# Reversed keys of the second chunk, and one weight tile for both chunks' left keys in the level products of a gated linear attention

## What was changed

The keys of the second chunk are held in reversed order of time: a copy `keys_back` (in the room of `pooled`) at level 0, and reversed in every `k_level` after it. In each block the left and right halves of the reversed chunk have changed places, so the second chunk's left keys lie where the first chunk has its right keys. `pack_keys` copies them into the first chunk's tile over those right keys, and one stationary tile of 128 then holds the left keys of both chunks; it is multiplied by the 128 right queries of both chunks. The masks of the levels are now 128 columns wide, with the reversed pattern for the second chunk; they have a room of their own in `late`, and are loaded on ScalarE's queue after the history branch. The values of the second chunk's tokens are reversed once, by a product with a reversed identity (`back`). `reach_keys` and `keep_keys` work on the two chunks separately. Level 0 keeps its eight products.

```
+            def turn_keys():
+                act.wait_ge(k_ready, HEADS)
+                last = keys[:, :, XW - 1:XW]
+                p, heads, one_apart = [list(d) for d in last.ap]
+                A.copy(keys_back[:, :, :], bass.AP(last.tensor, last.offset, [p, heads, [-1, P]])).then_inc(keys_right, 1)
+
+            def pack_keys(l):
+                act.wait_ge(keys_right, l + 2)
+                if l == 0:
+                    act.wait_ge(scores_done, 1)
+                A.copy(first_chunk(k_level[l], l, 1), second_chunk(l, l, 0)).then_inc(keys_packed, 1)

             def keep_keys(l):
                 act.wait_ge(keys_left, l)
-                act.wait_ge(keys_right, l)
-                A.copy(blocks(k_level[l + 1], l)[1], blocks(k_level[l], l)[1]).then_inc(keys_right, 1)
+                act.wait_ge(keys_right, l + 1)
+                own.mark(A.copy(first_chunk(k_level[l + 1], l, 1), first_chunk(k_level[l], l, 1)))
+                A.copy(second_chunk(l, l + 1, 1), second_chunk(l, l, 1)).then_inc(keys_right, 1)
+                own.settle()

             def reach_keys(l):
...
-                    dve.wait_ge(keys_right, l)
-                v.tensor_tensor(blocks(k_level[l + 1], l)[0], blocks(k_level[l], l)[0], siblings(own_decays(l), l)[1],
+                    dve.wait_ge(keys_right, l + 1)
+                own.mark(v.tensor_tensor(first_chunk(k_level[l + 1], l, 0), first_chunk(k_level[l], l, 0),
+                                         later_decays(l, 0), ALU.mult))
+                if l == 0:
+                    dve.wait_ge(keys_right, 1)
+                v.tensor_tensor(second_chunk(l, l + 1, 0), second_chunk(l, l, 0), later_decays(l, 1),
                                 ALU.mult).then_inc(keys_left, 1)
+                own.settle()

             # TensorE, level_products(n), n > 0
+                pe.wait_ge(keys_packed, l + 1)
                 for h in range(HEADS):
-                    for w in range(2):
-                        moving = query[:, h, CHUNK[w]].rearrange("p (n t) -> p n t", t=2 * half)[:, :, half:]
-                        out = level_scores(n)[:, 2 * h + w, :].rearrange("p (n t) -> p n t", t=half)
-                        last = mm(out, k_level[l][:, h, w * P:(w + 1) * P], moving, True, True)
+                    moving = query[:, h, SMALL:M].rearrange("p (n t) -> p n t", t=2 * half)[:, :, half:]
+                    out = level_scores(n)[:, h, :].rearrange("p (n t) -> p n t", t=half)
+                    last = mm(out, k_level[l][:, h, 0:P], moving, True, True)

             # TensorE, before the last query projection
                 if g == 3:
+                    pe.wait_ge(v_taken, 4)
+                    mm(ps[:, B_V[3], :], back, v_tok[:, 1, :], True, True).then_inc(v_done, 1)

             # ScalarE, before the history branch
+            act.wait_ge(v_done, 5)
+            A.copy(v_tok[:, 1, :], ps[:, B_V[3], :]).then_inc(v_taken, 1)

             # ScalarE, after the history branch
             act.dma_start(s_in[:, :, :], state_rec).then_inc(state_loaded, 16)
+            act.dma_start(masks_raw, tables[:, C_MASK:C_END]).then_inc(state_loaded, 16)
...
+            turn_keys()
             keep_keys(0)
             take_query(0)
...
             take_history(0)
             take_history(1)
+            pack_keys(0)
             hi(16)
+            pack_keys(1)
             take_gate(2)
             hi(17)
+            pack_keys(2)
             take_gate(3)
...
             tokens(0)
+            pack_keys(3)
             hi(21)
+            pack_keys(4)
             tokens(1)
+            pack_keys(5)
             hi(22, 23)
+            pack_keys(6)
...
+            act.wait_ge(picked, 1 + LEVELS)
             pool_high(0)
```

More of the change, by code:

```diff
@@ L94 @@
 C_COUNT = C_SEG + 2
-C_MASK = C_COUNT + 2 * len(WINDOWS)
-C_END = C_MASK + P + LEVELS * P // 2
+C_BACK = C_COUNT + 2 * len(WINDOWS)
+C_MASK = C_BACK + P
+C_END = C_MASK + LEVELS * P
 V_N1, V_N2, V_FG, V_SCALE, V_GN, V_CW, V_CB, V_LB = 0, 8, 16, 24, 28, 29, 29 + 3 * FT, 29 + 4 * FT
@@ L111, in level @@
         return (s // (2 * h) == q // (2 * h)) & (s % (2 * h) < h) & (q % (2 * h) >= h)
-    t[:, C_MASK:C_MASK + P] = np.eye(P)
+    t[:, C_BACK:C_BACK + P] = np.eye(P)[::-1]
     for n in range(LEVELS):
         queries = np.flatnonzero(np.arange(P) % 2 ** (n + 1) >= 2 ** n)
-        t[:, C_MASK + P + n * P // 2:C_MASK + P + (n + 1) * P // 2] = level(2 ** n)[:, queries]
+        at = C_MASK + n * P
+        t[:, at:at + P // 2] = level(2 ** n)[:, queries]
+        t[:, at + P // 2:at + P] = level(2 ** n)[::-1, queries]
     for i in range(SMALL):
@@ L164, in trunk @@
         qg = sb("qg", [P, KD, M])
-        tab = sb("tab", [P, C_END])
+        tab = sb("tab", [P, C_MASK])
         vec = sb("vec", [P, V_END])
@@ L256, in trunk @@
         pooled = part("pooled", HEADS, M)
+        keys_back = pooled[:, :, 0:P]
         s_halo, s_mid, s_end, s_in, s_dec = (part("s", HEADS, P) for _ in range(5))
@@ L260, in trunk @@
         k1_few, q0_few, q1_few = (part("few", HEADS, SMALL) for _ in range(3))
+        masks_raw = part("masks", LEVELS * P)
+        masks = masks_raw.bitcast(I32)
         at = room["at"]
@@ L267, in trunk @@
         ps = ctx.enter_context(nc.psum_tensor("ps", [P, 8, 512], F32))
-        ident, ones, tri = (tab[:, c:c + P] for c in (C_IDENT, C_ONES, C_TRI))
-        masks = tab[:, C_MASK:C_END].bitcast(I32)
+        ident, ones, tri, back = (tab[:, c:c + P] for c in (C_IDENT, C_ONES, C_TRI, C_BACK))
         one = tab[:, C_ONES:C_ONES + 1]
@@ L317, in trunk @@
         stat2_log = sem("stat2_log")
-        masks_loaded, sq1_summed, sq2_summed, y_pool = (
-            sem("masks_loaded"), sem("sq1_summed"), sem("sq2_summed"), sem("y_pool"))
+        keys_packed, sq1_summed, sq2_summed, y_pool = (
+            sem("keys_packed"), sem("sq1_summed"), sem("sq2_summed"), sem("y_pool"))
         f_scaled, f_under, bound_set = sem("f_scaled"), sem("f_under"), sem("bound_set")
@@ L398, in level_scores @@
         def level_scores(n):
-            return ps[:, B_LEVEL[n], :].rearrange("p (c t) -> p c t", c=2 * HEADS)
+            return ps[:, B_LEVEL[n], :].rearrange("p (h t) -> p h t", h=HEADS)
         def h_stats(j):
@@ L417, in siblings, with first_chunk, second_chunk, later_decays @@
             return [d.broadcast_to([P, HEADS, d.shape[2], 2 ** l]) for d in pairs(t)]
+        def first_chunk(t, l, side):
+            return blocks(t[:, :, 0:P], l)[side]
+        def second_chunk(l, level, side):
+            return blocks(k_level[level][:, :, P:2 * P] if level else keys_back, l)[1 - side]
+        def later_decays(l, chunk):
+            d = own_decays(l)
+            p, heads, one_apart = [list(e) for e in d.ap]
+            n, half = P >> l, 2 ** l
+            first, step = (2 * n - 1, -2) if chunk else (1, 2)
+            return bass.AP(d.tensor, d.offset + first, [p, heads, [step, n // 2], [0, half]])
         def own_sums(l):
@@ L462, in _ @@
                 unit(u)
-            sp.dma_start(tab[:, C_MASK:C_END], tables[:, C_MASK:C_END]).then_inc(masks_loaded, 16)
             sp.dma_start(wp[:, :, :], w_pool).then_inc(small_loaded, 16)
@@ L596, in _ @@
             with general_history(pe, "pe", hint_at, zero):
-                pe.wait_ge(v_taken, 4)
+                pe.wait_ge(v_taken, 5)
                 pe.wait_ge(hist["weights"], 16 * 8)
@@ L611, in level_products @@
                     pe.wait_ge(q_taken, HEADS)
+                    pe.wait_ge(keys_right, 1)
                     for h in range(HEADS):
@@ L614, in level_products @@
                             out = ps[:, B_LEVEL[0] + h // 2, (h % 2 * 2 + w) * P:(h % 2 * 2 + w + 1) * P]
-                            last = mm(out, k_level[0][:, h, w * P:(w + 1) * P], q_t[:, h, CHUNK[w]], True, True)
+                            last = mm(out, (k_level[0][:, h, 0:P], keys_back[:, h, :])[w], q_t[:, h, CHUNK[w]], True, True)
                     last.then_inc(scores_done, 1)
@@ L619, in level_products @@
                 pe.wait_ge(query_ready, l + 1)
+                pe.wait_ge(keys_packed, l + 1)
+                pe.wait_ge(keys_right, l + 1)
                 if l:
                     pe.wait_ge(keys_left, l)
-                    pe.wait_ge(keys_right, l)
                 if n == 1:
@@ L670, in turned @@
                     pe.wait_ge(keys_left, LEVELS)
-                    pe.wait_ge(keys_right, LEVELS)
+                    pe.wait_ge(keys_right, LEVELS + 1)
                     pe.wait_ge(few_keys, 1)
@@ L737, in _ @@
             for g in range(HEADS):
-                pe.wait_ge(v_taken, g + 1)
+                pe.wait_ge(v_taken, 5 if B_G[g] == B_V[3] else g + 1)
                 features(U_G + g, B_G[g], MAIN)
@@ L1504, in pick @@
                 if n == 0:
-                    dve.wait_ge(masks_loaded, 16)
+                    dve.wait_ge(tab_loaded, 16)
                     dve.wait_ge(a_zeroed, 1)
```

(22 more changed lines are left out.)

## The program it belongs to

```
def gla_chunk(S, q, k, g, v):
    G = cumsum(g, axis=time)                       # g: log of the forget gate, per feature d
    A[t, s] = sum_d q[t,d] * k[s,d] * exp(G[t,d] - G[s,d])   for s <= t, else 0
    o = A @ v + (q * exp(G)) @ S
    S_new = exp(G_last) * S + (k * exp(G_last - G)).T @ v
```

## The kernel as it stood

| | us |
|---|---|
| median of 3 runs | 363.5 (362.4 to 366.0) |
| the profiled execution's own time | 365.21 |
| its span, slowest core (all eight cores) | 363.3 (357.2 to 363.3) |
| PE busy | 339.2 (93%) |
| DVE busy | 244.4 (67%) |
| POOL busy | 223.3 (61%) |
| ACT busy | 191.1 (53%) |

### One profiled run, no edit

One profiled execution on the slowest core, in us unless ns is written; L12 is line 12 of the kernel. 1 busy time (PEld: TensorE's weight loads), 2 busy tenths in 40 slices (PEclk: granted clock), 3 DMA queues, 4 the chain that ended last, 5 costly groups with the idle time before them and its releaser, 6 DMA issues.

```text
span 363.3 us, 6484 instructions; the slowest of 8 cores (357.2 to 363.3 us)
## 1 busy us (share of the span) xinstructions
PE 339.2 (93%) x2566; PEld 325.7 (90%) x2566; DVE 244.4 (67%) x354; ACT 191.1 (53%) x301; POOL 223.3 (61%) x213
## 2 busy tenths in 40 slices
PE   1999997969999999999999999999999999999980
PEld 1898887968999899999999999999999999999980
DVE  2796869396686777587788889788787864231205
ACT  2883698174731444775555565565466556454310
POOL 0001101996598636686899999999979777445402
PEclk9999999999999999999999999999999999999997
DMA  7981843451412107665656565566666666565103
GB/s 160 320 279 58 226 186 115 120 149 60 117 60 74 50 2 192 196 178 184 175 159 193 174 175 175 178 181 175 177 189 182 182 189 176 172 180 178 58 0 118
DMA packets 19230, 55.52 MB, mean 153 GB/s; under 512 B 3958, under 2 KB 5622, under 8 KB 19196
## 3 DMA queue, kind: packets, MB, share of 16 engines
q1 hardware_dynamic: 17312, 54.63, 50.8%
q10 hardware_dynamic: 1884, 0.43, 0.7%
HBM read 53.34 MB, written 1.70 MB: 151 GB/s over the span
## 4 chain that ended last, share of the span: by engine, by line
PE 66%; DVE 10%; issue 3%; ACT 3%; DMA 2%; POOL 1%; DVEq 1%; ACTq 0%
PE ps L491 66%; DVE w_both L368 2%; DMA w_raw<-in_weights 2%; DVE late L1424 1%; DVE tree L1401 1%; DVE conv L1669 1%; POOL mix_lo L1779 1%; POOL act_f L1817 1%; DVE rstd L1216 1%; ACT conv L1169 0%; DVE x L1694 0%; DVE tree L1212 0%; DVE conv L1672 0%; DVE keys L1373 0%; DVE tree L1371 0%
## 5 line engine op out<-in xcount | busy, mean ns | idle before, releaser
L491 PE MATMUL ps<-h_hi,w_both 128*128 128x262 f32 (+1 forms) x896 | 165.5, 286 | 2.7 <-DVE w_both L368 2.7
L491 PEld LDWEIGHTS ps<-h_hi,w_both 128*128 128x128 f32 x896 | 138.9, 189 | 3.4 <-issue 2.2
L368 POOL TENSOR_TENSOR w_both<-w_raw,w_both 128x1024 fp32r<-128x1024 f32 x43 | 106.7, 2485 | 55.4 <-DVE keys L1354 33.9
L491 PE MATMUL ps<-h_lo,w_both 128*128 128x262 f32 (+1 forms) x448 | 127.4, 284 | 0.0
L351 ACT CAST w_both<-w_raw 128x1024 fp32r<-128x1024 f32 x86 | 88.8, 1039 | 20.7 <-DMA w_raw<-in_weights 20.6
L491 PEld LDWEIGHTS ps<-h_lo,w_both 128*128 128x128 f32 x448 | 85.0, 190 | 0.0
L368 DVE TENSOR_TENSOR w_both<-w_raw,w_both 128x1024 fp32r<-128x1024 f32 x43 | 63.6, 1480 | 31.5 <-ACT w_both L351 31.5
L491 PE MATMUL ps<-act_hi,w_both 128*128 128x262 f32 x352 | 64.4, 284 | 0.0
L491 PEld LDWEIGHTS ps<-act_hi,w_both 128*128 128x128 f32 x352 | 54.6, 189 | 0.0
L491 PE MATMUL ps<-act_lo,w_both 128*128 128x262 f32 x176 | 50.0, 284 | 0.0
L1669 DVE SCALAR_TENSOR_TENSOR conv<-ext,vec,conv 128x262 f32<-128x262 f32 x22 | 28.9, 1315 | 18.2 <-ACT conv L1169 18.2
(11 more groups left out here) (207 smaller groups left out, 488.9 us busy)
## 6 DMA issues: line engine op xcount, KB each, us to landing
w_raw<-in_weights SPq DMA_DIRECT2D x92, 512.0 KB, 3.8
x<-in_x_win SPq DMA_DIRECT2D x1, 1048.0 KB, 12.0
w_raw<-in_weights SPq DMA_DIRECT2D x4, 256.0 KB, 7.4
x_raw<-in_x_win SPq DMA_DIRECT2D x4, 224.0 KB, 7.0
x_raw<-in_x_win SPq DMA_DIRECT2D x2, 448.0 KB, 9.6
out_y<-x SPq DMA_DIRECT2D x2, 393.0 KB, 3.3
tab<-in_tables SPq DMA_DIRECT2D x1, 288.0 KB, 11.7
out_y<-x SPq DMA_DIRECT2D x1, 262.0 KB, 3.5
```

What stands on the lines that cost most here:

```text
L368: v.tensor_tensor(unit_lo(u), unit_raw(u), unit_hi(u).bitcast(F32), ALU.subtract).then_inc(done, 1)
L491: return nc.tensor.matmul(out, lhs, rhs, start=first, stop=last)
```

## Measured

Change in run time: +1.3%.

| | before | after |
|---|---|---|
| median us | 363.25 (362.4 to 366.0, 4 runs) | 369.33 (368.59 to 369.72, 4 runs) |
| after to before | | 1.0129 (95% interval 1.0088 to 1.017) |
| profiled execution's own time, span of its slowest core | 365.21, 363.3 | 369.32, 367.5 |
| mean granted TensorE clock, cores | 0.979 to 0.993 | 0.967 to 0.980 |

The change makes the kernel 1.3% slower, about 4.7 us by the ratio and 6.1 us by the medians; 363.0 us had been forecast, at most 367.0. From the page of the kernel after: the span, three rows of the 40 slices (9.2 us each), and the chain that ended last.

A forecast was written before the change was run, and what follows sets the result against it. TensorE was taken to bound the kernel where the change acts; +2.7 - 6.2 + 0.9 = -2.6 us for TensorE alone, held to -0.5 us by GpSimd, gave no change, 363.0 us. Range 359.5 to 367.0 us.

The forecast's parts named there:

- TensorE alone would come out at -2.6 us: TensorE's sum without GpSimd: +2.7 us late at level one, -6.2 us removed products, +0.9 us level six's lost gain.
- GpSimd holds it to -0.5 us: Last pooling: GpSimd ends at about 125.5 us, against TensorE's need at about 126.0 us before, leaving -0.5 us.
- Four products remove 0.9 us a level, 6.2 us over seven levels: Levels one to seven: four products instead of eight remove 8 x 0.11 us a level, 6.2 us in all.
- less 0.9 us at level six: Level six's gain is lost, since level seven's products already wait 0.41 us for VectorE's query multiply.
- The key chain makes TensorE 2.7 us late at level one: Before the levels: third DMA issue (0.66 us), turning copy (about 0.7 us) and split multiplies and copies delay TensorE 2.7 us.
- the product for the reversed values: Before the levels: one added 512-column product, about 0.9 us, absorbed by the 1.2 us wait for the queries.
- GpSimd's chain does not shrink, and holds the gain down: GpSimd works almost without pause from 95.33 to 124.53 us; its only slack is 1.71 us before 110.28 us.
- Slower, if the hand-overs of the split key chain cost more: Stall before the levels is 6 us, only 2 us come back: 367.5 us; chance of slower by over 1% 0.20.

## Afterwards

### Why the prediction was wrong

The main cause of the slowdown: with four products a level TensorE arrives 4.8 us early at the fourth pooling product, waits there 3.3 us for GpSimd, and after this idle time its clock is granted at 1.2 GHz for the outputs of the next heads. The wait takes back 3.7 us of the gain and the low clock costs another 5.2 us. With the wait filled by unused products the changed kernel took 0.9986 of the time before the change; with the fourth pooling product moved behind the third head's output, where GpSimd is ready, it took 0.9883; as changed it took 1.0129. Below, "the stretch" is the time between two table loads of ScalarE, one behind the last gate and one ahead of the feed-forward block; the savings of all seven levels and the loss fall into it.

- **The step that failed: "TensorE alone would come out at -2.6 us; GpSimd holds it to -0.5 us. I forecast no change."** The wait was taken as costing only its own length. It was sized at 2.1 us and came out at 3.3 us, and nothing was charged for what follows an idle TensorE. The rows showed 21 records in 5 us at clock 0.50 where there had been 39 at 1.00, and 5.2 us of loss. The Trainium skill, TensorE: Matmul & The Clock Gate, section "HAM oscillation — how this bites in real kernels", describes this for a wait on a DMA: the clock is throttled during the wait, and the next group of products starts cold. This case's trace agrees, for a wait on GpSimd, with 0.50 behind a 3.3 us wait and 1.00 where the same wait was filled. The Trainium skill, on the same page, section "What's actually happening", has two levels, 1.2 and 2.4 GHz; the 0.50 and 1.00 here are these.
- **"Four products remove 0.9 us a level, 6.2 us over seven levels, less 0.9 us at level six": right in size, not in place.** A level went from 16 records in 2.00 us to 8 in 1.16 us. With no wait left for GpSimd, the stretch shrank from 72.7 us to 67.7 us, about 5 us where 5.3 had been summed. Level six kept its gain: level seven, which had waited 0.3 to 0.4 us for VectorE, no longer waited at all. What was lost instead were two new waits for VectorE on TensorE, 0.5 us before level three and 0.7 us behind level seven.
- **"The key chain makes TensorE 2.7 us late at level one": right in sign, too large.** From VectorE's copy of the few log gates to the table load behind the last gate it is 36.3 us before and 37.6 us after (means of eight cores), so 1.3 us. The chain did get longer (VectorE's second key multiply waits 3.39 us for the turned keys), but the wait of TensorE for the queries grew only from 1.2 to 1.3 us. Whether the product for the reversed values, two records of 512 columns issued ahead of the last query projection, was absorbed as forecast or is part of the 1.3 us, no run separates.
- **"GpSimd's chain does not shrink, and holds the gain down": right as far as it goes.** From its weight split at 95.96 us to the end of the last pooling it took 29.2 us before and 28.9 us after. Priced as a wait alone, the forecast was -0.5 us for the whole kernel; with the idle time filled the measured ratio of 0.9986 is -0.5 us too, give or take 1.5 us. That agreement is luck: unhindered, TensorE gained 4.2 us and not 2.6, and the wait took back 3.7 us and not 2.1, and the two errors cancelled.
- **"Slower, if the hand-overs of the split key chain cost more": the result was slower, but not for that reason.** With four products a level put into the kernel before, and none of the key chain's changes (so that the second chunk's scores are wrong), it became 4.2 us slower (369.4 against 365.2 us).

### What to carry to other kernels

When work is taken off the engine that bounds a stretch, find the next engine that it will then have to wait for, and subtract the time at which the bounding engine arrives from the time at which the other is done; if that leaves the matrix engine idle for microseconds, the price is the wait and then the following work at half clock, which here was the larger part (5.2 against 3.7 us). The cure was order: something that was ready, issued in front of the product that was not, turned 1.3% slower into 1.2% faster. Read the granted clock beside the busy share, since the busy row is full at either clock.

### What the runs showed of the hardware that was not expected

- Work that nobody needs made a kernel faster: 14 records in 3.26 us, put into TensorE's wait, turned 1.0129 times the kernel before into 0.9986 times.
- Removing 28 products from the kernel before, and adding nothing, made it slower by 4.2 us (369.4 against 365.2 us). On one core of that run the idle time was a 3.1 us wait for ScalarE instead of GpSimd, and the clock fell behind it too (0.61 from 120 to 125 us).
- The same 3.3 us wait on all eight cores was followed by low-clock stretches of different length: the stretch between the two ScalarE table loads that frame this part was 2.6, 4.5 or 6.3 us longer than with the wait filled (73.8, 75.7 and 77.5 us against 71.2 us), although TensorE was busy without a gap after the wait. No run shows what sets the length.
- A product of this type with 64 moving columns costs as much as one with 128. At a level without a wait on core 5 the next work starts 1.74 us after the first of 16 records of 64 columns, and 0.91 us after the first of 8 records of 128: 0.11 us from record to record in both.
